# A 31-tap depthwise convolution on VectorE: the samples' part as products over overlapping views and sums

### What does this kernel compute?

```python
def causal_depthwise_conv(x_full, w, b):      # w: (31, 512)
    y = lax.conv_general_dilated(x_full, w[:, None, :], window_strides=(1,), padding='VALID',
                                 dimension_numbers=('NWC', 'WIO', 'NWC'), feature_group_count=c)
    return y + b

z = x @ w_in + b_in
z_a, z_b, z_g, q, z_m = jnp.split(z, SPLITS, axis=-1)
u = z_a[..., :D_A] * jax.nn.sigmoid(z_a[..., D_A:])
u_full = jnp.concatenate([buf_a, u], axis=1)
c_a = causal_depthwise_conv(u_full, w_conv_a, b_conv_a)
y_a = jax.nn.silu(layer_norm(c_a, ln_a_g, ln_a_b)) @ w_a_out
```

### What was edited?

Block by block, `samples_product` multiplies all 31 windows of the samples by the weights in one operation of 8x8x31 = 1984 elements per partition, into a scratch area laid over `cb`. `samples_sum` reduces the innermost 31 to one. These eight pieces stand behind the taps of the four q units and the first four zb units. `samples_bias` adds the bias for all blocks once behind the last tap. A tap keeps only its four operations over the prompt.

```diff
--- before.py
+++ after.py
@@ -389,7 +389,9 @@
         sg = blocks_of(v, JA, T)
         v, sah = share(JA * T, ("sah", JA, T))
         ca = blocks_of(v, JA, T)
-        cb = cut(JB * T, JB)
+        cb_flat = cut(JB * T)
+        cb = blocks_of(cb_flat, JB, T)
+        taps_of = cb_flat[:, 0:DEC * DSEQ * K_A].rearrange("p (b t k) -> p b t k", b=DEC, t=DSEQ)
         v, oTl = share(JC * T, ("oTl", JC, T))
         qT, part = blocks_of(v, JC, T), blocks_of(v, 2, T)
         v = cut(DEC * P + H_C * N_MEM + 2 * D_C)
@@ -514,6 +516,7 @@
         eps_ready, bn_done, sa_lin, mg_part = sem("eps_ready"), sem("bn_done"), sem("sa_lin"), sem("mg_part")
         lg_zero, pos_read = sem("lg_zero"), sem("pos_read")
         glu_done = sem("glu_done")
+        taps_made, taps_summed = sem("taps_made"), sem("taps_summed")
         conv_b_done = sem("conv_b_done")
         conv_a_tap = sem("conv_a_tap")
         negmax = sem("negmax")
@@ -613,6 +616,11 @@
         def seg_a(j, k, n):
 
             return ua[:, j, K_A - 1 + SEQ:LEN_A].rearrange("p (b s) -> p b s", b=DEC)[:, :, k:k + n]
+
+        def windows_a(j):
+
+            seg = seg_a(j, 0, DSEQ)
+            return bass.AP(tensor=seg.tensor, offset=seg.offset, ap=[seg.ap[0], seg.ap[1], [1, DSEQ], [1, K_A]])
 
         def seg_b(j, k, n):
             return zb[:, j, K_B - 1 + SEQ:LEN_B].rearrange("p (b s) -> p b s", b=DEC)[:, :, k:k + n]
@@ -1363,17 +1371,34 @@
                     dve.wait_ge(glu_done, 2 * (JA * l + j + 1))
                     frees(dve.tensor_scalar(ca[:, j, 0:SEQ], ua[:, j, 0:SEQ], col(l, "w_conv_a", K_A * j),
                                             col(l, "b_conv_a", j), ALU.mult, ALU.add), l, "za", 2 * j)
-                    ins = dve.tensor_scalar(samp(ca[:, j, SEQ:T]), seg_a(j, 0, DSEQ), col(l, "w_conv_a", K_A * j),
-                                            col(l, "b_conv_a", j), ALU.mult, ALU.add)
-                ins.then_inc(conv_a_tap, 1)
+                for j in range(JA):
+                    emptied(dve, l, "za", 2 * j)
                 def tap(k):
 
-                    dve.wait_ge(conv_a_tap, K_A * l + k)
+                    if k > 1:
+                        dve.wait_ge(conv_a_tap, K_A * l + k - 1)
                     for j in range(JA):
-                        w = col(l, "w_conv_a", K_A * j + k)
-                        mac(ca[:, j, 0:SEQ], ua[:, j, k:k + SEQ], w, ca[:, j, 0:SEQ])
-                        ins = mac(samp(ca[:, j, SEQ:T]), seg_a(j, k, DSEQ), w, samp(ca[:, j, SEQ:T]))
+                        ins = mac(ca[:, j, 0:SEQ], ua[:, j, k:k + SEQ], col(l, "w_conv_a", K_A * j + k),
+                                  ca[:, j, 0:SEQ])
                     ins.then_inc(conv_a_tap, 1)
+
+                def samples_product(j):
+
+                    if j:
+                        dve.wait_ge(taps_summed, JA * l + j)
+                    dve.tensor_tensor(taps_of, windows_a(j), col(l, "w_conv_a", K_A * j, K_A).unsqueeze(1).unsqueeze(1)
+                                      .to_broadcast([P, DEC, DSEQ, K_A]), ALU.mult).then_inc(taps_made, 1)
+
+                def samples_sum(j):
+
+                    dve.wait_ge(taps_made, JA * l + j + 1)
+                    dve.reduce_sum(samp(ca[:, j, SEQ:T]), taps_of, AX.X).then_inc(taps_summed, 1)
+
+                def samples_bias():
+
+                    dve.wait_ge(taps_summed, JA * (l + 1))
+                    biases = col(l, "b_conv_a", 0, JA).unsqueeze(2).to_broadcast([P, JA, T - SEQ])
+                    dve.tensor_tensor(ca[:, :, SEQ:T], ca[:, :, SEQ:T], biases, ALU.add).then_inc(conv_a_tap, 1)
 
                 def largest(n):
 
@@ -1397,6 +1422,8 @@
                           [(l, "zg", n) for n in range(JB)])
                 after = {(l, "zb", 4): [0, 1], (l, "zb", 5): [2, 3], (l, "zb", 6): [8], (l, "zg", 0): [4, 5, 6, 7, 9]}
                 taps = list(range(1, K_A))
+                keys = [(l, "q", n) for n in range(JC)] + [(l, "zb", n) for n in range(4)]
+                pieces = {key: ((samples_product, samples_sum)[n % 2], n // 2) for n, key in enumerate(keys)}
                 for key in passed:
                     split_for(plan.unit_done[plan.unit_of[key]])
                     for n in after.get(key, ()):
@@ -1404,8 +1431,11 @@
                     if key == (l, "zg", 5):
                         probabilities()
                     tap(taps.pop(0))
+                    if key in pieces:
+                        pieces[key][0](pieces[key][1])
                 for k in taps:
                     tap(k)
+                samples_bias()
                 def samples_lo(q):
 
                     dve.wait_ge(oh_ready, (H_C + 2) * l + H_C + q + 1)
```

### Where does the old version spend its time?

The page is one execution under the profiler, slowest core; times in us unless marked ns, Lnnn a source line. Parts: engine busy times, 40 slices in busy tenths (PEclk is TensorE's granted clock), DMA queues, the critical chain, the costliest instruction groups (busy, mean ns, idle before and its releaser), DMA issues. The chain is left out here.

```text
span 1943.7 us, 30275 instructions
## 1 busy us (share of the span) xinstructions
PE 1823.2 (94%) x11505; PEld 1559.2 (80%) x11506; DVE 1455.3 (75%) x2077; ACT 1050.0 (54%) x1188; POOL 135.4 (7%) x159
## 2 busy tenths in 40 slices
PE   7998999899998998999979989999999999999993
PEld 7887899799987988899857757878787888888772
DVE  6998686755536999767665667888888888887666
ACT  4353754444424444474344555676777676765553
POOL 1110000000001010000020001020202020201000
PEclk9999999999999999999979999999999999999997
DMA  7554344254443555444326679999999999995763
GB/s 263 204 222 184 116 147 144 104 173 152 148 145 109 197 198 195 152 142 141 130 101 251 258 259 350 360 352 357 350 357 348 361 349 371 340 376 205 258 238 90
DMA packets 119394, 447.10 MB, mean 230 GB/s; under 512 B 11057, under 2 KB 11185, under 8 KB 118785
## 3 DMA queue, kind: packets, MB, share of 16 engines
q1 hardware_dynamic: 112288, 424.45, 59.1%
q0 software_dynamic: 7008, 21.34, 3.4%
HBM read 435.68 MB, written 12.67 MB: 231 GB/s over the span
## 5 line engine op out<-in xcount | busy, mean ns | idle before, releaser
L645 DVE TENSOR_TENSOR wpl<-e_ring,wph 128x2048 fp32r<-128x2048 f32 x269 | 607.2, 2290 | 98.4 <-ACT wph L639 97.5
L639 ACT CAST wph<-e_ring 128x2048 fp32r<-128x2048 f32 x269 | 502.2, 1904 | 140.1 <-DMA e_ring<-experts 71.5
L589 DVE TENSOR_TENSOR wl<-ring,wh 128x1024 fp32r<-128x1024 f32 x234 | 285.0, 1222 | 199.5 <-ACT wh L583 198.9
L1773 PE MATMUL psum<-xTh,wh 128*128 128x320 f32 x1184 | 376.1, 318 | 37.8 <-DVE wl L589 21.3
L1774 PE MATMUL psum<-xTl,wh 128*128 128x320 f32 x1184 | 370.7, 313 | 0.0
L1775 PE MATMUL psum<-xTh,wl 128*128 128x320 f32 x1184 | 370.4, 313 | 0.0
L583 ACT CAST wh<-ring 128x1024 fp32r<-128x1024 f32 x234 | 243.6, 1046 | 157.6 <-PE psum L1794 71.2
L2039 PE MATMUL psum<-wph,xe 128*128 128x512 f32 (+1 forms) x768 | 298.0, 388 | 14.8 <-issue 12.0
L2040 PE MATMUL psum<-wph,xe 128*128 128x512 f32 (+1 forms) x768 | 292.0, 380 | 0.0
L2041 PE MATMUL psum<-wpl,xe 128*128 128x512 f32 (+1 forms) x768 | 291.3, 379 | 0.0
L1773 PEld LDWEIGHTS psum<-xTh,wh 128*128 128x128 f32 x1184 | 226.5, 191 | 50.7 <-DVE wl L589 30.6
(11 more groups left out here) (319 smaller groups left out, 2272.3 us busy)
## 6 DMA issues: line engine op xcount, KB each, us to landing
e_ring<-experts SPq DMA_DIRECT2D x264, 1024.0 KB, 6.1
ring<-stream SPq DMA_DIRECT2D x274, 512.0 KB, 3.2
lnp<-rows POOLq DMA_DIRECT2D x4, 1024.0 KB, 6.0
x<-x POOLq DMA_DIRECT2D x3, 512.0 KB, 6.1
arena<-x0T SPq DMA_DIRECT2D x2, 640.0 KB, 6.1
o_a<-arena POOLq DMA_DIRECT2D x2, 540.0 KB, 7.6
o_k<-arena POOLq DMA_DIRECT2D x2, 512.0 KB, 6.5
o_v<-arena POOLq DMA_DIRECT2D x2, 512.0 KB, 8.2
```

What stands on the lines that cost most here:

```text
L589: dve.tensor_tensor(wl[:, q % SPLITS, :], ring[:, u % SLOTS, :], wh[:, q % SPLITS, :].bitcast(F32), ALU.subtract).then_inc(lo_done, 1)
L639: act.copy(wph[:, SLOT_OF[m % NPOS], :], ring_place(m).rearrange("p u c -> p (u c)")).then_inc(hi_e, 1)
L645: dve.tensor_tensor(wpl[:, s, :], ring_place(m).rearrange("p u c -> p (u c)"), wph[:, s, :].bitcast(F32), ALU.subtract).then_inc(lo_e, 1)
L1773: pe.matmul(out, h[:, k], hi[:, k], start=(k == 0), stop=False)
```

### What were the times without the change?

| | before |
|---|---|
| median of 3 runs | 1944.51 us |
| span of the profiled execution | 1943.7 us |
| TensorE (PE) busy | 1823.2 us, 94% |
| VectorE (DVE) busy | 1455.3 us, 75% |
| ScalarE (ACT) busy | 1050.0 us, 54% |
| granted TensorE clock, 140 to 160 us | 1.00 |
| granted TensorE clock, 160 to 180 us | 0.91 |
| granted TensorE clock, 180 to 200 us | 1.00 |
| TensorE and VectorE busy, 147 to 175 us | 23.36 and 27.34 of 28 us |

### Faster or slower?

Slower: a run takes 0.73% more time than it did.

The changed kernel takes 1957.89 us (median of 4 runs, 1957.43 to 1958.16) beside 1943.63 us of the kernel before in the same comparison. The ratio is 1.0073, 95% interval 1.0059 to 1.0087: slower by 14.3 us, where 1942.5 us was forecast.

The account below looks back on a forecast made before the run. VectorE and TensorE were taken to run at nearly equal pace, TensorE waiting only at VectorE's longer blocks. About 3.0 us lost, against 4.2 less 0.4 gained, left 0.9 us per layer, 1.8 in all: 1942.5 us, range 1936.5 to 1950.

Parts of the forecast that it names:

- Prices: VectorE's costs: about 2.15 us per product or sum, 0.21 us per small operation; 8 us less work per layer.
- In the q, k and v stretch: Input projection: four pieces cost 8.6 us there, and twelve shorter taps give back 10.
- The block before unit zb 4: Three taps, 7.43 us, get three pieces: 6.4 us more, 2.5 less, so the two splits come about 3.9 us later.
- TensorE's wait of 0.9 us: Wait at 102.65 in layer 0, 0.91 us, forecast to grow to nearly 5.
- The block of five taps: VectorE's block before TensorE's 3.34 us wait: shrinks by 4.2 us, gains 0.4 of bias.
- The wait of 3.34 us: TensorE's wait at 162.46 in layer 0, behind the block of five taps that was to shrink.
- The clock counts zero: Granted clock's fall to 0.91 after the long wait may move to the new wait; counted as zero.
- My strongest way to a slower kernel: Overlapping view or rows of 31 at half rate: each piece costs 4.3 us, total about 1955 us; slower overall given 0.24.
- 3.0 us of cost at zb: What remains per layer of the later splits before zb 4, after 0.9 us is absorbed at the next wait.

### Why was the prediction wrong?

**The main cause.** The change puts eight operations of 2.14 us each into two stretches of the input projection, q and zb, where TensorE soon runs out of split weights, and it takes time away where VectorE then only idles. TensorE waits longer, and behind its long waits it runs for some microseconds near half its clock. The time from VectorE's first tap to TensorE's product with the attention probabilities (the attention product; this time is the front of the stage) grew from 106.2 to 111.9 us in layer 0. With the same eight operations moved to places where VectorE had idled, it was 103.6 us, and the kernel took 1948.6 us in place of 1957.9 us. With the four of the q stretch put back it was 107.7 us (the kernel took 1951.8 us), with the four of the zb stretch put back 106.9 us (1946.2 us, no slower than before the change).

Step by step:

- *Prices: 2.15 us for a product or a sum, 0.21 us for a small operation, 8 us less work for VectorE per layer.* Right. A piece takes 2.14 us from start to start (47.38 to 49.52). A tap takes 2.37 us before (47.35 to 49.72) and 1.58 us after (45.80 to 47.38), so a small operation is 0.20 us; the 2.45 us that were taken for a tap are the length of its merged row. VectorE's busy time fell by 15.5 us in two layers. The Trainium skill, in VectorE: DVE Perf Modes, the section on the fixed extra latency of SBUF-source operations, gives (N + 151)/0.96 ns for an fp32 tensor_tensor, by which one of 1984 elements takes an estimated 2224 ns; the trace has 2.22 us, with the overlapping view and its rows of 31.
- *In the q, k and v stretch four pieces cost 8.6 us and twelve taps give back 10, so nothing is lost there.* As a balance against the kernel before this nearly held: from the first tap to TensorE's wait before unit zb 4 it was 54.4 us in both layers before, 56.0 and 54.2 us after. What it missed is the order. The cost comes first: splits are 4.85 us apart in the q stretch where they had been 3.5, and at most two units are ahead, so TensorE waits 1.08 and 1.83 us before the second and third k unit, and in layer 0 it then runs at a granted clock of 0.63 for 4 us. What the taps give back over the eight k and v units comes later and only makes up for it. With no pieces in the q stretch the same part took 51.2 us in layer 0.
- *The block before unit zb 4 comes 3.9 us later and TensorE's wait of 0.9 us grows to nearly 5.* Near: 3.24 us in layer 0 and 4.84 us in layer 1. The splits came 2.5 us later in layer 0 (103.83 for 101.37), as VectorE had started the block 1.6 us earlier (92.42 for 94.02).
- *The block of five taps shrinks by 3.8 us, so VectorE frees TensorE earlier.* This step failed altogether, and with it the whole gain of the forecast. The block did shrink, from 12.42 to 8.50 us and 0.42 for the bias, and VectorE then idled 6.9 us. All of the width-4 convolution stands behind the split of the third g unit, whose load is issued only 5.6 us behind the start of TensorE's attention product. From that product to the end of TensorE's last long wait it is 29.10 us before and 29.09 us after, and 29.16 us with the samples' products and sums left out. The wait of 3.34 us that I meant to shorten did go, and that of 2.06 us behind it, which I had not looked at, grew to 5.72 us.
- *The clock counts zero.* Wrong. The granted clock was 0.63 for 4 us behind the waits for k units, 0.57 for 4 us behind the wait before zb 4, and 0.52 for 5 us behind the last long wait. At full clock these stretches of layer 0 would be 5.6 us shorter (0.37 and 0.43 of 4, 0.48 of 5). In layer 1 it stayed at 1.00 behind the waits for k units and was 0.83 over the 20 us around the wait before zb 4. The tail of the stage, from the last long wait to the first product with the attention output, took 22.7 us in place of 20.5 us in layer 0, and 22.7 in place of 22.2 us in layer 1, where the clock had been slow in the kernel before too. The Trainium skill, in TensorE: Matmul & The Clock Gate, the part on the clock gate, says that TensorE's clock is put down to half when it has idled; by that rule a long wait is paid for a second time, behind it, and the trace agrees with its 0.52. What this costs shows in the kernel before by itself: behind a wait of 2.06 us at clock 1.00 the tail of layer 0 was 20.5 us, behind one of 2.02 us with the slow clock the tail of layer 1 was 22.2 us.

Put together, the forecast was 3.0 us of cost at zb less 3.8 us of gain behind it, per layer, which it put down as 0.9 us faster. The 3.0 us with the gain at nothing and the slow clock's 5.6 us make 8.6 us in layer 0, where 7.9 us were measured. This sum is an estimate from the traces; no run held the waits and took the clock away.

What less work for VectorE could win in this order of the stage is small. With all of the samples' work out, some 26 us of VectorE's time per layer, the stage was 2.5 us shorter in layer 0 and 4.2 us in layer 1 than in the kernel before.

My strongest way to a slower kernel was a low rate of the new operations. It did not occur; the slower time came at full rate.

What stays open: how the loss divides between waits and clock in the front. The waits ahead of the attention product grew by 3.1 us in layer 0 (7.2 for 4.1), and the slow stretches are worth about 3.2 us (0.37 and 0.43 of 4 us each); the front grew by 5.7 us, so the two overlap a little or a part of the waits is hidden elsewhere. Open is also why the kernel with only the zb pieces put back (1946.2 us) did better by 5.6 us than the one with only the q pieces put back (1951.8 us), when their fronts differ by 0.8 us in layer 0.

### What carries over to other kernels?

Here the engine that feeds another in small turns was not bound by its total, but by the stretches in which its feeds came slower than the consumer used them up. Take the time of each block between feeds, before and after, against what the consumer holds in stock, and do not offset a longer block by shorter ones that come later. Before counting a shortened block as won, follow what the engine does next: if its next step waits for a load that the consumer itself releases, the gain is idle time. And look for the idle places of the helping engine in the trace; work put there was free while it fitted (a product and a sum, 4.5 us, in a gap of 6.9 us left the time from the attention product to the end of the last long wait at 29.1 us), and twice as much made it 33.3 us. And a wait can cost twice: look at the granted clock behind it.

### What did the runs show of the hardware?

An operation over a four-dimensional view with overlapping rows of 31 elements and a broadcast second operand ran at the rate of a plain one: 2.22 us for 1984 elements, with 2.29 us for a plain 2048. A reduction of 1984 to 64 took 2.21 us. The slow clock showed itself behind single waits of 3.2 us (0.57 in the next 4 us) and of 5.7 us (0.52 in the next 5 us), and not behind the single waits of about 1 us. Between these either came out. Behind two waits of 1.08 and 1.83 us within 5 us the granted clock was 0.63 for 4 us in layer 0, and behind two of 1.18 and 1.75 us it stayed at 1.00 in layer 1. In the kernel before it was 1.00 behind a wait of 2.06 us, and 0.91 over the 20 us around one of 2.02 us.
